# One slot of a hand-written order moved: the scaling of a block's attention output in slot b + 11 in place of b + 12

## The chip, the cores and the metric

One Trainium2 chip, 8 cores, one launch. Each core runs the same program on its own prompt and on two of the sixteen sample streams. The metric is the device time of the slowest core in microseconds (us), the median over executions.

## What is computed

One inference step of a one-layer encoder: RMS norm and an in-projection (1024 to 2304), a gated causal convolution of width 3 beside a sliding-window attention (8 query heads, 2 key/value heads, head dimension 64, chunks of 64, two past chunks and 16 pinned meta rows, learned sinks and a relative bias), an RMS norm of each of the two groups, an out-projection, a squared-ReLU MLP (1024 to 4096 to 1024) and a final norm. The part that matters here is the attention group and its norm:

```python
o = sink_attention(q, k, v, bias, sinks)          # (tokens, 512)
merge = concatenate([rms_norm(y_conv, g_conv), rms_norm(y_attn, g_attn)]) @ w_out
h = h + merge
h = h + square(relu(rms_norm(h) @ w_up)) @ w_down
```

The prompt has 8192 tokens and 16 meta tokens, the sample 2 x 32 tokens for each core.

## The kernel before

**Tiling.** The 64 blocks of 128 prompt tokens are worked in 17 passes: passes 0 to 14 of four blocks, pass 15 of two, pass 16 (`LAST`) of two and the 64 sample tokens as a third. `U0[p]` is the number of a pass's first block, `u = U0[p] + s` the number of block `s`. W_in and W_out stay in SBUF; the MLP's weights stream through a ring of six buffers of 512 KB, 32 pieces for each pass (16 up, 16 down), issued by GpSimd.

**What runs beside what.** After a prologue the loop over `r` runs 32 slots. In slot i TensorE works piece i of the MLP of pass r (`up_piece` in slots 0 to 15, `down_piece` in slots 16 to 31: 16 matmuls of 512 columns each), and just ahead of it the attention items of pass r + 1 that `PLAN[r + 1][i]` lists. After slot 31 come the out-projection of pass r + 1 (`out_proj`) and the in-projection of pass r + 2 (`project`). Attention of pass 0 has no MLP beside it: it runs in the prologue, with weight casts (`PRO_CAST`) and norms of pass 1 (`PRO_NORM`) after some slots.

**The order of the attention items.** `plan(p)` (line 132) writes it by hand. Block s begins in slot b = step x s, with step 6 for passes 0 and 1, 5 for passes 2 to 15 and 8 for `LAST`. For passes 0 to 15 its items stand in these slots:

- `score` k = 0 to 3 in b to b + 3: TensorE forms the scores of two heads in PSUM (lines 606, 608), VectorE adds the bias and takes the negated maximum (1185, 1186, 1192), ScalarE the exponential (936). The score of pair k waits for the exponential of pair k - 2.
- `prob` k in b + 1 to b + 4: VectorE scales the exponentials (1197, 1204, 1211).
- the turn of the probabilities: passes 0 and 1 on TensorE in b + 5 and b + 6 (615), copied out by VectorE (1224); later passes by one DMA transpose of SP's queue (1523) issued behind the last `prob`.
- `value` in b + 8: TensorE multiplies with the values into PSUM tensor `OB` (644, 647); ScalarE squares the output (943), VectorE adds the squares up (1227, 1229).
- `ssqa` in b + 10: TensorE sums over partitions (652), ScalarE takes the logarithm into `LA` (948), VectorE subtracts the convolution group's (1233).
- `scale` in b + 12: ScalarE takes the exponential of `LA` (951), then VectorE multiplies `OB` with it into `YA` (1237) and counts the semaphore `m_ya` up. TensorE has no part in it.

`OB` is one PSUM bank. So `value` of block u waits for `m_ya >= u`, that is until the block before it is scaled (line 626), and it stands in slot b + 13 as counted from that block with step 5, in b + 14 with step 6. The logarithm of block u (946) waits for it too. The out-projection (`out_proj`) waits for every block's `m_ya` too.

**The order within a slot.** TensorE: the items, then the piece. ScalarE: `relu` of the piece's first half (981), the items (`scale` ahead of a later block's `score`), `relu` and square of the second half (981, 985). VectorE: `score` items, the square of the first half (1305), the `prob` items, and last the `att_late` items, among them `scale`. In slots 16 to 31 there is no relu or square. Norms of the next x blocks follow in slots 20, 23, 26 and 29 (`XNORM_SLOT`), and `down_add` (1269) ends VectorE's slots 23 and 31; TensorE needs its banks from slot 24 on. The x block that the norm of slot 23 reads is loaded by GpSimd behind ring piece 27 (`stage_x`, 1414).

Of the kernel before, what the change touches and what calls it, by code (L numbers as in the profile page):

```python
# [50 lines left out]
def build(S_TOK):  # L51
# [52 lines left out]
    LAST = NP - 1  # L104
# [25 lines left out]
    TPP = (0, 1)  # L130

    def plan(p):
        slots = [[] for _ in range(32)]
        step, sp, tr, pv, sq, ya = (5 if p >= len(TPP) else 6, 1, 5, 8, 10, 12) if p < LAST else (8, 2, 8, 12, 14, 15)
        for s in range(NS[p]):
            b = step * s
            for k in range(4):
                slots[b + sp * k].append(("score", s, k))
            for k in range(4):
                slots[b + sp * k + 1].append(("prob", s, k))  # L140
            if p in TPP:
                slots[b + tr].append(("turn", s, 0))
                slots[b + tr + 1].append(("turn", s, 1))
            slots[b + pv].append(("value", s, 0))
            slots[b + sq].append(("ssqa", s, 0))
            slots[b + ya].append(("scale", s, 0))
        slots[4].insert(0, ("ssqc", 0, 0))
        return slots
    PLAN = [plan(p) for p in range(NP)]

    PRO_CAST = {1: 9, 4: 10, 7: 11, 10: 12, 12: 13, 15: 14, 18: 15, 21: 16, 24: 17, 27: 18}
# [1516 lines left out]
```

## Time and profile before

| | us |
|---|---|
| runs: median of 3 (lowest to highest) | 2997.21 (2992.29 to 3375.73) |
| profiled execution, its own time | 2997.1 |
| its span, slowest core (core 1) | 2995.6 |
| spans of the eight cores | 2977.7 to 2995.6 |
| TensorE busy | 2761.3 (92%) |
| VectorE busy | 1506.8 (50%) |
| ScalarE busy | 1283.5 (43%) |
| GpSimd busy | 425.5 (14%) |

The profiled execution's own time is 1.5 us over its span. Its work is read on core 1, the slowest. A pass takes some 170 us in the middle of the run. "Idle before" is the time for which an engine stood still ahead of an instruction, with what released it behind the arrow.

### The profile page before, as it was taken

The numbers are of one execution on the slowest core, as the hardware profiler recorded it, in microseconds if no ns is written. First come the engines' busy times: TensorE is split into PE (matmuls) and PEld (weight loads), VectorE is DVE, ScalarE is ACT, GpSimd is POOL, SyncE is SP. The second block draws the span as 40 slices with busy tenths as digits, with TensorE's granted clock in tenths as the row PEclk, the third lists the DMA queues.
The fourth block names the chain that finished last, engine by engine and source line by source line (L and its number), as shares of the span: only waits on it lengthen the run. The fifth ranks groups of instructions, "written<-read, shape, count | busy, mean of one in ns | idle before, by whom it ended". The sixth has DMA issues, their size and how long they took to land.

```text
span 2995.6 us, 46217 instructions; the slowest of 8 cores (2977.7 to 2995.6 us)
## 1 busy us (share of the span) xinstructions
PE 2761.3 (92%) x13899; PEld 1279.7 (43%) x13899; DVE 1506.8 (50%) x3545; ACT 1283.5 (43%) x3336; POOL 425.5 (14%) x800
## 2 busy tenths in 40 slices
PE   6386999999999999999999999999999999999687
PEld 2133444444444444444444444444444444544443
DVE  4655464563736365462736455373636546352531
ACT  3536254352626344362525445362635435251431
POOL 1001111111111111011111111111111111112111
PEclk9588999999999999999999999999999999999999
DMA  9777656465564646465564646556564646555764
GB/s 211 177 131 218 190 146 170 124 189 140 169 184 145 189 133 168 127 186 157 160 185 132 178 126 181 138 173 174 153 186 136 170 122 185 134 173 144 192 182 137
DMA packets 353984, 487.88 MB, mean 163 GB/s; under 512 B 255160, under 2 KB 255616, under 8 KB 349776
## 3 DMA queue, kind: packets, MB, share of 16 engines
q0 software_dynamic: 111040, 421.49, 46.8%
q1 hardware_dynamic: 242096, 61.28, 12.0%
q10 hardware_dynamic: 608, 2.16, 0.3%
q8 instruction: 119, 1.95, 0.3%
q14 instruction: 121, 0.99, 0.1%
HBM read 391.94 MB, written 51.61 MB: 148 GB/s over the span
## 4 chain that ended last, share of the span: by engine, by line
PE 71%; DVE 13%; DMA 6%; issue 6%; ACT 3%; DVEq 0%; POOL 0%; ACTq 0%; POOLq 0%; SPq 0%
PE p_bank L709 26%; PE p_bank L692 24%; PE p_bank L550 8%; PE p_bank L671 7%; DVE s_REG L1138 3%; DMA s_RT<-xp 3%; DVE s_XH L1279 2%; PE p_bank L606 2%; DVE s_REG L1116 1%; DMA s_REG<-s_REG 1%; PE p_bank L644 1%; DMA s_XH<-wup 1%; ACT s_XB L774 1%; PE p_bank L608 1%; DVE p_bank L1185 1%
## 5 line engine op out<-in xcount | busy, mean ns | idle before, releaser
L692 PE MATMUL p_bank<-s_HNT,s_ring 128*128 128x512 bf16 (+2 forms) x4352 | 937.0, 370 | 18.1 <-ACT s_RT L981 7.4
L709 PE MATMUL p_bank<-s_ring,s_HID 128*128 128x512 bf16 (+1 forms) x4160 | 921.6, 381 | 30.6 <-DVE s_XH L1269 30.6
L709 PEld LDWEIGHTS p_bank<-s_ring,s_HID 128*128 128x128 bf16 (+1 forms) x4160 | 399.9, 98 | 516.2 <-issue 58.3
L692 PEld LDWEIGHTS p_bank<-s_HNT,s_ring 128*128 128x128 bf16 x4352 | 411.8, 98 | 443.9 <-issue 28.6
L550 PE MATMUL p_bank<-s_XNT,s_WIN 128*128 128x512 bf16 (+2 forms) x2448 | 510.1, 370 | 7.9 <-DVE s_YC L1143 6.7
L981 ACT ACTIVATE s_RT<-p_bank 128x512 f32<-128x512 f32 (+2 forms) x544 | 311.5, 574 | 251.6 <-PE p_bank L692 246.3
L550 PEld LDWEIGHTS p_bank<-s_XNT,s_WIN 128*128 128x128 bf16 x2448 | 239.1, 98 | 270.8 <-issue 13.5
L936 ACT ACTIVATE s_REG<-p_bank,s_SM 128x209 f32<-128x209 f32 (+1 forms) x520 | 222.0, 436 | 204.4 <-DVE s_SM L1192 204.4
L1305 DVE TENSOR_TENSOR s_HID<-s_RT 128x512 bf16<-128x512 f32 (+2 forms) x272 | 180.4, 663 | 254.5 <-ACT s_RT L981 254.5
L1486 POOL DMA_DIRECT2D s_ring<-wdn_s x272 | 145.9, 536 | 898.2 <-PE p_bank L709 500.8
L1486 POOL DMA_DIRECT2D s_ring<-wup_s x256 | 135.4, 529 | 677.3 <-PE p_bank L692 410.4
L774 ACT ACTIVATE s_XB<-s_XH 128x1024 bf16<-128x1024 f32 (+1 forms) x69 | 73.0, 1058 | 286.7 <-DVE s_XH L1250 219.7
L1072 DVE TENSOR_SCALAR s_XB<-s_RT,s_ST 128x1024 bf16<-128x1024 f32 (+2 forms) x58 | 43.8, 755 | 301.1 <-ACT s_ST L781 301.1
L1185 DVE TENSOR_TENSOR p_bank<-p_bank,s_BIAS 128x384 f32<-128x384 f32 x256 | 143.6, 561 | 96.9 <-PE p_bank L608 96.5
L1211 DVE TENSOR_SCALAR s_REG<-s_REG,s_SM 128x192 bf16<-128x192 f32 (+1 forms) x520 | 188.3, 403 | 0.0
L985 ACT ACTIVATE s_HID<-s_RT 128x512 bf16<-128x512 f32 (+2 forms) x272 | 165.9, 610 | 25.8 <-ACT s_RT L981 1.1
L1192 DVE TENSOR_REDUCE s_SM<-p_bank 128x2 f32<-128x418 f32 x260 | 153.9, 592 | 28.1 <-DVE p_bank L1186 1.4
L774 ACT ACTIVATE s_XB<-s_RT 128x1024 bf16<-128x1024 f32 (+2 forms) x58 | 61.2, 1056 | 244.8 <-DMA s_RT<-xp 230.6
L1250 DVE SCALAR_TENSOR_TENSOR s_XH<-p_bank,s_SM,s_XH 128x512 f32<-128x512 f32 (+1 forms) x130 | 97.5, 751 | 105.5 <-PE p_bank L671 105.5
L1269 DVE TENSOR_TENSOR s_XH<-p_bank,s_XH 128x512 f32<-128x512 f32 (+1 forms) x130 | 85.5, 687 | 107.1 <-PE p_bank L709 107.1
L671 PE MATMUL p_bank<-s_WOUT,s_YC 128*128 128x512 bf16 (+1 forms) x520 | 134.6, 382 | 0.4 <-DVE s_ring L1091 0.4
L671 PE MATMUL p_bank<-s_WOUT,s_YA 128*128 128x512 bf16 (+1 forms) x520 | 134.3, 381 | 0.0
(147 smaller groups left out, 2036.6 us busy)
## 6 DMA issues: line engine op xcount, KB each, us to landing
s_ring<-wdn_s POOLq DMA_DIRECT2D x272, 512.0 KB, 4.4
s_ring<-wup_s POOLq DMA_DIRECT2D x256, 512.0 KB, 4.6
yp<-s_XH POOLq DMA_DIRECT2D x64, 512.0 KB, 3.1
s_XH<-xp POOLq DMA_DIRECT2D x60, 512.0 KB, 7.8
s_RT<-xp POOLq DMA_DIRECT2D x56, 512.0 KB, 5.1
s_XH<-wup POOLq DMA_DIRECT2D x16, 1024.0 KB, 10.1
s_HID<-win POOLq DMA_DIRECT2D x9, 1024.0 KB, 12.2
wdn_s<-wdn POOLq DMA_DIRECT2D x16, 512.0 KB, 14.0
```

Of the source, the lines that this page charges most:

```text
L550: t = e.matmul(bt[:, 0:T], lhsT=WIN[:, k, 128 * blk:128 * (blk + 1)], rhs=XNT[:, k, 0:T], start=(k == 0), stop=(k == 7))
L671: t = e.matmul(bt[0:n, :], lhsT=lt, rhs=WOUT[:, k, 512 * half:512 * (half + 1)], start=(k == 0), stop=(k == 7))
L692: t = e.matmul(bt[:, 0:T], lhsT=wt[:, k, 128 * a:128 * (a + 1)], rhs=HNT[:, k, 0:T], start=(k == 0), stop=(k == 7))
L709: t = e.matmul(bt[0:n, :], lhsT=hv[:, 4 * q + kc, c0:c0 + n], rhs=wt[:, kc, :], start=(q == 0 and kc == 0), stop=(q == 7 and kc == 3))
L774: e.activation(out=junk[0:n, :], in_=src[0:n, :], func=AF.Square, accum_out=ST[0:n, c:c + 1]).then_inc(m_nss, 1)
L936: t = e.activation(out=PF[i][0:n, g, 0:n_keys(p, s) + 17], in_=sv[:, g, :], func=AF.Exp, bias=NM[i][0:n, g:g + 1], accum_out=DEN[i][0:n, g ...
L981: e.activation(out=RTB[f % 2][:, 0:T], in_=bank[g_no[("up", r, f)] % 4][:, 0:T], func=AF.Relu).then_inc(m_relu, 1)
L985: e.activation(out=hid(r)[:, f, :], in_=RTB[1][:, 0:T], func=AF.Square).then_inc(m_hida, 1)
L1185: e.tensor_tensor(out=sv[:, :, 17:], in0=sv[:, :, 17:], in1=bias, op=ALU.add)
L1211: t = e.tensor_scalar(out=PB5[0:n, k, 0:nch, g, :], in0=PF[i][0:n, g, 17:17 + 64 * nch].rearrange("p (c k) -> p c k", k=64), scalar1=REC[i ...
L1305: e.tensor_tensor(out=hid(r)[:, f, :], in0=RTB[0][:, 0:T], in1=RTB[0][:, 0:T], op=ALU.mult).then_inc(m_hidv, 1)
L1486: e.dma_start(out=ring[w % 6][:], in_=wup_s[i] if i < 16 else wdn_s[i - 16]).then_inc(m_ring[w % 6], 16)
```

## The change

The sixth number of the tuple in `plan` goes from 12 to 11 for all passes but the last. `scale` of a block is put in slot b + 11; its instructions, their operands and their semaphores stay as they are. The tuple of `LAST` stays. With `ya` = 11 a `scale` stands in slots 11, 16, 21 and 26 of passes 2 to 15 (12, 17, 22, 27 before) and in 11, 17, 23 and 29 of passes 0 and 1 (12, 18, 24, 30 before).

```diff
     def plan(p):
         slots = [[] for _ in range(32)]
-        step, sp, tr, pv, sq, ya = (5 if p >= len(TPP) else 6, 1, 5, 8, 10, 12) if p < LAST else (8, 2, 8, 12, 14, 15)
+        step, sp, tr, pv, sq, ya = (5 if p >= len(TPP) else 6, 1, 5, 8, 10, 11) if p < LAST else (8, 2, 8, 12, 14, 15)
         for s in range(NS[p]):
             b = step * s
```

## Rows read from the trace of the kernel before

**Rows 1.** The page: engines' shares, and TensorE's slices with its granted clock
```profile
PE 2761.3 (92%) x13899; PEld 1279.7 (43%) x13899; DVE 1506.8 (50%) x3545; ACT 1283.5 (43%) x3336; POOL 425.5 (14%) x800
...
PE   6386999999999999999999999999999999999687
...
PEclk9588999999999999999999999999999999999999
```

**Rows 2.** Waits of TensorE, us 425 to 2830: total, times, longest
```profile
PE p_bank L709 <- DVE s_XH L1269: 29.0, 14, 3.5
PE p_bank L644 <- DVE s_YA L1237: 21.2, 14, 1.7
PE p_bank L692 <- ACT s_RT L981: 7.4, 6, 2.5
...
PE p_bank L606 <- ACT s_REG L936: 5.0, 14, 1.1
```

**Rows 3.** Who waited for L1237 in the whole run: total, times
```profile
  PE p_bank L644: 21.2, 14
```

**Rows 4.** Timeline of TensorE, slots 12 and 13 of one pass: start, us, what
```profile
1147.09 3.61 PE L692 MATMUL p_bank<-s_HNT,s_ring 128*128 128x512 bf16 x16
1152.28 0.82 PE L644 MATMUL p_bank<-s_REG,s_VBD 128*128 128x256 bf16 x6 [1.58 <-DVE s_YA L1237]
...
1153.58 7.07 PE L692 MATMUL p_bank<-s_HNT,s_ring 128*128 128x512 bf16 x32
```

**Rows 5.** Timeline of ScalarE, VectorE and SP's queue, slots 10 to 12, same pass
```profile
1140.01 1.49 SPq L1523 DMA_TRANSPOSE s_REG<-s_REG  x1
...
1142.70 0.28 DVE L1233 TENSOR_TENSOR s_REG<-s_REG,s_LC 128x128 f32<-128x128 f32 x1
...
1145.26 0.60 ACT L981 ACTIVATE s_RT<-p_bank 128x512 f32<-128x512 f32 x1 [0.82 <-PE p_bank L692]
...
1147.01 0.73 DVE L1211 TENSOR_SCALAR s_REG<-s_REG,s_SM 128x192 bf16<-128x192 f32 x2
...
1147.65 0.56 DVE L1185 TENSOR_TENSOR p_bank<-p_bank,s_BIAS 128x384 f32<-128x384 f32 x1
...
1149.13 0.60 ACT L981 ACTIVATE s_RT<-p_bank 128x512 f32<-128x512 f32 x1 [0.82 <-PE p_bank L692]
1149.62 0.30 ACT L951 ACTIVATE s_REG<-s_REG 128x128 f32<-128x128 f32 x1
...
1149.83 0.69 DVE L1305 TENSOR_TENSOR s_HID<-s_RT 128x512 bf16<-128x512 f32 x1 [0.83 <-ACT s_RT L981]
...
1150.81 0.73 DVE L1211 TENSOR_SCALAR s_REG<-s_REG,s_SM 128x192 bf16<-128x192 f32 x2
...
1151.45 0.68 DVE L1237 TENSOR_TENSOR s_YA<-p_bank,s_REG 128x512 bf16<-128x512 f32 x1
```

**Rows 6.** Timeline of the prologue, around slots 11 and 17 of pass 0
```profile
117.76 0.69 DVE L1224 COPY s_REG<-p_bank 128x1024 bf16<-128x1024 bf16 x1 [1.07 <-PE p_bank L615]
118.04 0.30 ACT L951 ACTIVATE s_REG<-s_REG 128x128 f32<-128x128 f32 x1
...
139.15 0.69 DVE L1224 COPY s_REG<-p_bank 128x1024 bf16<-128x1024 bf16 x1 [1.33 <-PE p_bank L615]
```

**Rows 7.** Timeline of slots 11 and 12 beside pass 1's attention (r = 0)
```profile
294.44 0.68 DVE L1224 COPY s_REG<-p_bank 128x1024 bf16<-128x1024 bf16 x1
295.27 0.44 PE L615 MATMUL p_bank<-s_GFIN,s_REG 128*128 128x128 bf16 x5
```

**Rows 8.** Timeline of TensorE at slot 24, in two passes
```profile
1197.30 3.61 PE L709 MATMUL p_bank<-s_ring,s_HID 128*128 128x512 bf16 x16 [2.05 <-DVE s_XH L1269]
...
1539.81 5.30 PE L709 MATMUL p_bank<-s_ring,s_HID 128*128 128x512 bf16 x16 [3.53 <-DVE s_XH L1269]
```

**Rows 9.** All cores: span and granted clock, slowest and fastest
```profile
core 1: 2995.6 us, clock 0.972
...
core 4: 2977.7 us, clock 0.975
```

## The prediction

> **What bounds the kernel now.** I read the page first. TensorE is busy for 92% of the span and at nine tenths or more in 33 of the 40 slices, with the granted clock at nine tenths or more in them; the others are the first four and the last three [rows 1]. So in the passes in the middle the time is TensorE's own work plus the moments in which it stands still, and a change in the order of ScalarE's and VectorE's work can only move these moments. The second view is the list of TensorE's waits in the stretch from 425 to 2830 us, where the attention of passes 2 to 15 and most of pass 16 runs. Two lines carry it: 29.0 us for VectorE's `down_add` and 21.2 us for the scaling of the block before (line 644 waits for L1237), in 14 waits, the longest 1.7 us [rows 2]. Passes 2 to 15 are 14, so the wait comes once in each of them, 21.2 / 14 = 1.51 us at a time. Asked for L1237 alone, the whole run shows the same 21.2 us and 14 waits, so passes 0 and 1 have none [rows 3].
>
> The third view says where in the pass it stands and why. TensorE ends the 16 matmuls of slot 12 at 1147.09 + 3.61 = 1150.70 us and starts `value` of block 1 at 1152.28, after 1.58 us of idle time ended by L1237 [rows 4]. In slot 12 VectorE did the square of the first half (1149.83, not before the relu that TensorE's own slot 12 feeds), then `prob` (1150.81), then the scaling at 1151.45 for 0.68 us, to 1152.13 [rows 5]. The scaling is last in VectorE's slot, the slot's first half is ready only when TensorE is through half of it, and `value` of the next block stands first in TensorE's slot 13. The other blocks' scalings of these passes fall in slots 17, 22 and 27, where no relu and no square holds VectorE back, and nobody waits for them.
>
> **The change part by part.** No instruction is added or taken away, no DMA is moved, and the order of SP's and POOL's queues is the same. Two instructions for each block (ScalarE's exponential, 0.30 us, and VectorE's product, 0.68 us) go one slot forward.
>
> *Block 0 of passes 2 to 15, slot 12 to 11.* The input is there: the subtraction L1233 of slot 10 ends at 1142.98. ScalarE takes the exponential after the relu of slot 11 (1145.26 + 0.60), so at about 1145.9 to 1146.2. VectorE's `prob` of slot 11 ends at 1147.01 + 0.73 = 1147.74, and the product follows, to about 1148.4 [rows 5]. TensorE wants it at 1150.70 [rows 4]: 2.3 us to spare. The wait of 1.58 us is gone whole, there and, by the same pattern, in the other 13: -21.2 us.
>
> What is late next? First, the score chain of slot 12 on VectorE: L1185 stood at 1147.65 and now starts at about 1148.4, 0.7 us later, so the maximum is ready near 1149.7. ScalarE's exponential for it comes after the relu at 1149.13 to 1149.73 and, before, after L951 as well, which is now out of the way: it starts when it did, at 1149.8 [rows 5]. The square of the first half starts at 1149.83 as before. Second, `value` also waits for the DMA transpose of block 1's probabilities, issued at 1140.01 [rows 5], 10.7 us ahead. Third, the scores of slot 13 wait for an exponential of slot 11, which is late by 0.2 to 0.3 us with over 3 us to spare. I put the cost of all three at nothing; the bounds are 0 and, if one of them came to take the wait's place whole, 21.2 us. I take 0, since each has its margin in the rows.
>
> *Blocks 1 to 3 of these passes.* 17 to 16, 22 to 21 and 27 to 26: VectorE and ScalarE run ahead of TensorE there and none of the scalings is waited for. Cost 0; what a product of 0.68 us could cost at worst, if it stood on TensorE's path, is 14 x 0.68 = 9.5 us for one of the blocks.
>
> *Pass 0, in the prologue.* TensorE is not the bound here; VectorE, ScalarE and their hand-overs are. In slot 11 the scaling now stands ahead of the copy of block 1's turned probabilities (L1224), which ran at 117.76 while ScalarE's exponential came only at 118.04 to 118.34, behind a weight cast. VectorE will wait for it, do 0.68 us, and copy at about 119.2: 1.4 us later. The scaling is then gone from slot 12, which gives 0.7 back on VectorE. Net +0.7 to +1.4. In slot 17 the product fits into an idle time of 1.33 us ahead of the copy at 139.15 and is gone from slot 18: -0.7 [rows 6]. The third and fourth blocks should come out near zero. Sum 0 to +0.7; I take +0.4.
>
> *Pass 1 (r = 0).* In slot 11 the product goes ahead of the copy at 294.44, for which TensorE's second turn, at 295.27, waits as soon as it is delayed [rows 7]: +0.68 at most, I take +0.6. Its other blocks lie in slots where VectorE is idle.
>
> **The sum.** -21.2 + 0.4 + 0.6 = -20.2 us. From the profiled execution's 2997.1 us that is 2976.9; the median of the runs shown is 2997.2, practically the same. Forecast 2977 us, 0.7% faster. That lies within the 2% that a measurement of this kernel can about tell from no change. The stretch from slot 13 on then simply runs earlier with respect to everything before it: ring loads, norms and stores are all released by TensorE's pieces or their followers.
>
> A rule of the Trainium skill bears on what the wait costs. After the wait of 1.58 us the next 32 matmuls of the pass take 7.07 us, 0.22 each, as at the 2.4 GHz level before it; after the wait of 3.53 us at slot 24 of another pass 16 matmuls took 5.30 us, and 3.61 after one of 2.05 [rows 4, 8]. The page "TensorE: Matmul & The Clock Gate", section "What's actually happening", has it that the array's clock falls to half when TensorE has been idle and comes back when it works again. Were that so for these waits too, each would carry the 5.30 - 3.61 = 1.7 us as well and the change would bring 14 x 1.7 = 24 us more; the rows after this wait speak against it.
>
> **The rivals.**
>
> *A. Another wait takes the place, in part.* In slot 13 or 14 TensorE waits for a relu's bank or for an exponential (7.4 and 5.0 us in the list now, [rows 2]), because the stop of 1.58 us also let ScalarE and VectorE catch up. With half of the gain lost the time is 2997.1 - 10.6 + 1.0 = 2987.5; with all lost, 2998. For it: VectorE's slot 12 is full from 1147.65 to 1152.13 [rows 5]. Against it: the product alone, 0.68 us of that, was what ended last, and it leaves this slot.
>
> *B. Slower: the time saved is waited for at slot 24, and the clock falls.* The wait for `down_add` there hangs on the load of an x block (2.05 us in one pass, 3.53 in another). If the load's end did not move with TensorE, the wait would grow by 1.5 us in each pass, to 3.5, where a piece took 5.30 in place of 3.61 [rows 8]: 2997.1 + 1.0 + 14 x 1.7 = 3022 us. It decides from the point where most waits at slot 24 are nearer to 3.53 than to 2.05 us. Against it: the load is issued behind a ring piece that waits for TensorE's slot 21, after the wait that goes.
>
> *C. The product comes no earlier.* If in slot 11 VectorE reached it only in slot 12's time, because ScalarE's exponential hung behind something, the wait would stay: 2997 to 2998. Against it: L1233 is done 2.9 us before the relu ahead of the exponential ends [rows 5].
>
> *D. A fall of the clock behind each of the 14 waits goes with them:* 2976.9 - 24 = 2953.
>
> **How the numbers follow.** Forecast 0.82, A 0.10, B 0.02, C 0.04, D 0.02. Around each case lies the spread between cores: 2977.7 to 2995.6 in one execution [rows 9], of which the slowest counts, and of which nothing in the change is a part; the median of three is known to some 5 to 8 us. That makes the forecast's own range 2969 to 2988. The half-lost case lies at 2987.5, so I end the range at 2992: 2968 to 2992, with under 2 in 10 left out. No case reaches 2% (60 us) on either side: faster 0.01, within 2% 0.98, slower 0.01.
>
> **What would show it right or wrong.** In the waits of TensorE the line L644 for L1237 must be gone or near zero; the lines for L981, L936 and L1269 must stay about as they are. In the timeline of a pass the product must stand in slot 11's time, about 2 us ahead of TensorE's slot 13, and a pass must be 1.5 us shorter. In the prologue TensorE's first matmul of the out-projection comes 0 to 1 us later, and in r = 0 a wait of L615 for L1224 of about 0.6 us appears. I would be wrong if one of the other waits had grown by 10 us or more, or if the waits at slot 24 were near 3.5 us.

## The result, and the profile after

| | before | changed |
|---|---|---|
| ratio changed / before (95% interval) | 1 | 0.9939 (0.9915 to 0.9964) |
| lowest run, us | 2986.27 | 2968.36 |
| median of all 8 runs, us | 3046.49 | 2973.8 |
| span of the profiled execution, slowest core, us | 2995.6 | 2967.8 |
| spans of the eight cores, us | 2977.7 to 2995.6 | 2954.1 to 2967.8 |

The ratio compares undisturbed executions; the two medians don't, since among the eight runs of before four were stretched to 3096 to 3376 us by a slower state of a die that any kernel can fall into. The kernel is 0.6% faster, where 0.7% and 2977 us had been forecast. The ratio applied to the 2997.1 us of the profiled execution gives 2978.8 us (2971.6 to 2986.3).

The page of the changed kernel, with the engines' shares and TensorE's slices and clock, is the first view. It answers to [rows 1]:

```profile
PE   5386999999999999999999999999999999999887
...
PEclk9588999999999999999999999999999999999998
```

In the middle of the rows nothing can be seen: a slice is some 75 us, and the change is worth under 2 us in each pass of 170. The second view is the list of TensorE's waits from 425 us to 2805 (total, times, longest), against [rows 2]:

```profile
PE p_bank L709 <- DVE s_XH L1269: 32.1, 14, 3.9
PE p_bank L692 <- ACT s_RT L981: 6.8, 6, 2.8
PE p_bank L606 <- ACT s_REG L936: 4.9, 14, 1.1
```

The line of L644 for L1237, 21.2 us in 14 waits, is gone. The other three stand at 32.1, 6.8 and 4.9 us where they stood at 29.0, 7.4 and 5.0. The next view is the timeline of all engines in slots 10 to 13 of one pass, with TensorE's rows from its own timeline below it. It answers to [rows 4, 5]:

```profile
1140.67 0.28 DVE L1233 TENSOR_TENSOR s_REG<-s_REG,s_LC 128x128 f32<-128x128 f32 x1
...
1143.23 0.60 ACT L981 ACTIVATE s_RT<-p_bank 128x512 f32<-128x512 f32 x1 [0.82 <-PE p_bank L692]
1143.73 0.30 ACT L951 ACTIVATE s_REG<-s_REG 128x128 f32<-128x128 f32 x1
...
1144.98 0.73 DVE L1211 TENSOR_SCALAR s_REG<-s_REG,s_SM 128x192 bf16<-128x192 f32 x2
1145.07 3.61 PE L692 MATMUL p_bank<-s_HNT,s_ring 128*128 128x512 bf16 x16
...
1145.62 0.68 DVE L1237 TENSOR_TENSOR s_YA<-p_bank,s_REG 128x512 bf16<-128x512 f32 x1
...
1146.22 0.56 DVE L1185 TENSOR_TENSOR p_bank<-p_bank,s_BIAS 128x384 f32<-128x384 f32 x1
...
1147.80 0.69 DVE L1305 TENSOR_TENSOR s_HID<-s_RT 128x512 bf16<-128x512 f32 x1 [0.23 <-ACT s_RT L981]
```

```profile
1148.52 0.82 PE L644 MATMUL p_bank<-s_REG,s_VBD 128*128 128x256 bf16 x6
...
1149.81 7.07 PE L692 MATMUL p_bank<-s_HNT,s_ring 128*128 128x512 bf16 x32
```

The product L1237 follows slot 11's `prob` and ends at 1146.30. TensorE wants it at 1148.52, 2.2 us later, and starts `value` straight behind its matmuls. As counted from TensorE's first matmul of slot 12, the score's chain (L1185) starts 0.6 us later than before, and the square after it (L1305) is not late: the relu of its half sets it.

Measured between TensorE's own marks the gain is larger than the wait shown. Counted from the first matmul of line 578 (slot 4 of every pass), `value` of slot 13 starts at 36.98 us before and at 35.24 after (median over eight cores and eleven passes), 1.74 us earlier, where the view gave 1.58. A mark is the start of one given matmul of the pass, counted in this way. From 45.18 to 75.46 us every mark is 1.74 us earlier, and a pass without a fall of the clock goes from 170.1 to 168.2 us. Most of what is beyond 1.74 comes behind slot 24, where the median wait of the eight cores is 1.74 us in place of 1.81. The 14th of the waits was shorter than the others, 0.57 us, and its mark moves by 0.73.

### The profile page after: what moved, and what is told of

It is laid out like the page before. It is cut to its first block, busy times and chain, and to the rows that moved or that the text cites. A ratio compares the mean times of both kernels' runs of the same rounds, so it can differ in the third digit from the quotient of the medians.

```text
span 2967.8 us, 46217 instructions; the slowest of 8 cores (2954.1 to 2967.8 us)
## 1 busy us (share of the span) xinstructions
PE 2760.7 (93%) x13899; PEld 1281.5 (43%) x13899; DVE 1507.4 (51%) x3545; ACT 1281.9 (43%) x3336; POOL 423.3 (14%) x800
## 3 DMA queue, kind: packets, MB, share of 16 engines
q8 instruction: 119, 1.95, 0.3%
## 4 chain that ended last, share of the span: by engine, by line
PE 73%; DVE 12%; DMA 6%; issue 5%; ACT 3%; DVEq 0%; POOL 0%; ACTq 0%; POOLq 0%; SPq 0%
PE p_bank L709 27%; PE p_bank L692 25%; PE p_bank L550 9%; PE p_bank L671 7%; DVE s_REG L1138 3%; DMA s_RT<-xp 3%; DVE s_XH L1279 2%; PE p_bank L606 2%; DMA s_XH<-wup 1%; DVE s_REG L1116 1%; PE p_bank L644 1%; ACT s_XB L774 1%; PE p_bank L608 1%; DVE s_REG L1132 1%; DVE p_bank L1185 1%
## 5 line engine op out<-in xcount | busy, mean ns | idle before, releaser
L709 PE MATMUL p_bank<-s_ring,s_HID 128*128 128x512 bf16 (+1 forms) x4160 | 924.2, 381 | 33.8 <-DVE s_XH L1269 33.8
L1305 DVE TENSOR_TENSOR s_HID<-s_RT 128x512 bf16<-128x512 f32 (+2 forms) x272 | 180.4, 663 | 246.2 <-ACT s_RT L981 246.2
L1185 DVE TENSOR_TENSOR p_bank<-p_bank,s_BIAS 128x384 f32<-128x384 f32 x256 | 143.4, 560 | 81.6 <-PE p_bank L608 81.1
L1269 DVE TENSOR_TENSOR s_XH<-p_bank,s_XH 128x512 f32<-128x512 f32 (+1 forms) x130 | 85.4, 686 | 108.8 <-PE p_bank L709 108.8
L1397 POOL DMA_DIRECT2D yp<-s_XH x64 | 34.5, 539 | 701.8 <-DVE s_XH L1279 701.8
```

The lines of the kernel that those rows point to most:

```text
L709: t = e.matmul(bt[0:n, :], lhsT=hv[:, 4 * q + kc, c0:c0 + n], rhs=wt[:, kc, :], start=(q == 0 and kc == 0), stop=(q == 7 and kc == 3))
L1185: e.tensor_tensor(out=sv[:, :, 17:], in0=sv[:, :, 17:], in1=bias, op=ALU.add)
L1305: e.tensor_tensor(out=hid(r)[:, f, :], in0=RTB[0][:, 0:T], in1=RTB[0][:, 0:T], op=ALU.mult).then_inc(m_hidv, 1)
```

## Experiments

The marks from line 578 on serve in all of them: in median they are the same on each chip up to slot 23. The first three, the one with the product ahead of `prob` and the tripled product are edits of the kernel before, the one with the product in slot b + 12 and the one a slot further are edits of the changed kernel. Four kernels (block 0 alone, its complement, the product in slot b + 12, and the product ahead of `prob`) ran on another chip, where cores 0 to 3 had stretches of 3 to 7 us with a granted clock of 0.81 (28 to 53 in the passes counted); so times of theirs are read by ratio or by marks. A "fall" below is one to the 1.2 GHz level.

**Block 0 of passes 2 to 15 alone.**

```diff
-            slots[b + ya].append(("scale", s, 0))
+            slots[b + (11 if p >= 2 and s == 0 and p < LAST else ya)].append(("scale", s, 0))
```

> Only block 0 of passes 2 to 15 is scaled in slot b + 11; every other block stays in b + 12. Theory: TensorE's wait in slot 13 of these 14 passes is the whole effect. Then the 14 waits of line 644 for L1237 are gone, `value` of slot 13 starts 1.74 us earlier in the pass (36.98 to 35.24 us behind the pass's line 578, as between the two traces), and the time is that of the changed kernel, ratio to before 0.992 to 0.995. Rival: the other blocks' scalings carry a part (the changed kernel's passes are 1.86 us shorter and not 1.58, the length of the wait). Then the ratio lies nearer to 1, 0.996 or more.

Ratio 0.9932 (0.9909 to 0.9956), that of the whole change. `value` stands at 35.24 us. Its waits of TensorE, 425 to 2830 us, have no line for L1237:

```profile
PE p_bank L709 <- DVE s_XH L1269: 29.6, 14, 3.9
PE p_bank L606 <- ACT s_REG L936: 4.7, 13, 1.0
PE p_bank L692 <- ACT s_RT L981: 4.0, 4, 1.7
```

So 14 of the 62 moved scalings carry all of the gain that can be seen.

**The complement.**

```diff
-            slots[b + ya].append(("scale", s, 0))
+            slots[b + (11 if p < LAST and (p < 2 or s > 0) else ya)].append(("scale", s, 0))
```

> The complement: blocks 1 to 3 of passes 2 to 15 and all blocks of passes 0 and 1 are scaled in b + 11, block 0 of passes 2 to 15 stays in b + 12. Theory: nothing in the middle passes, the 14 waits stay at 21 us in all; passes 0 and 1 cost what the prediction has for them, 1.0 us, or nothing. Ratio 0.999 to 1.001. Rival (other blocks carry a part): 0.995 to 0.998 with the 14 waits still there.

Its time decides nothing: 3011.6 and 3017.9 us stand beside 3000.7 to 3015.6 for the kernel before. The marks do decide: `value` at 36.98, unchanged like every mark up to slot 23, and a median of 170.3 us for a pass. Waits of TensorE in the same stretch:

```profile
PE p_bank L709 <- DVE s_XH L1269: 31.8, 14, 4.2
PE p_bank L644 <- DVE s_YA L1237: 21.1, 14, 1.6
```

**Passes 0 and 1 alone.**

```diff
-            slots[b + ya].append(("scale", s, 0))
+            slots[b + (11 if p < 2 else ya)].append(("scale", s, 0))
```

> Only passes 0 and 1 are scaled in b + 11. The prediction had +0.4 us for pass 0 (bounds 0 and +0.7) and +0.6 for pass 1. Theory: from line 717's first matmul to the first one of the out-projection (line 671) +0.4 us, and a wait of line 615 for L1224 of some 0.6 us in r = 0. Rival: the stretches are bound by the loads of the weights there, so both costs are hidden: the stretches from line 578 of pass 0 to that of pass 1 (138.6 us, median of the cores) and on to that of pass 2 (198.4) stay within the spread of the cores, though the wait may show.

One run took 3001.5 us, beside 2993.2 to 2999.6 for the kernel before, which a single run can't tell from no change. In the prologue the marks are the same on all cores within 0.06 us. From the first `ssqa` (line 652) to the second it is 13.44 us before and 14.12 here, +0.67; from the second to the third 21.38 and 20.78, -0.60; from the third to the fourth no difference. Pass 0 costs 0.07 us up to there; the whole stretch from line 717 to the out-projection, 158 to 163 us over the cores, is too uneven to show it. The whole changed kernel has the same figures, and its timeline around slot 11 shows the +0.67, against [rows 6]:

```profile
116.00 0.30 ACT L951 ACTIVATE s_REG<-s_REG 128x128 f32<-128x128 f32 x1
116.40 0.69 DVE L1237 TENSOR_TENSOR s_YA<-p_bank,s_REG 128x512 bf16<-128x512 f32 x1 [1.74 <-ACT s_REG L951]
117.01 0.68 DVE L1224 COPY s_REG<-p_bank 128x1024 bf16<-128x1024 bf16 x1
117.83 0.69 PE L615 MATMUL p_bank<-s_GFIN,s_REG 128*128 128x128 bf16 x5 [2.63 <-DVE s_REG L1224]
```

VectorE waits 1.74 us for the exponential behind ScalarE's weight cast, and TensorE's second turn waits 2.63 us, where before it waited 1.37. In slot 12 the product is missing and gives half of it back. For pass 1 the timeline of the changed kernel has the wait that was foreseen, where [rows 7] had none, and twice its size:

```profile
293.37 0.44 PE L615 MATMUL p_bank<-s_GFIN,s_REG 128*128 128x128 bf16 x5 [1.16 <-DVE s_REG L1224]
```

But the stretch that holds it, from line 578 of pass 1 to that of pass 2, is 198.4 us before, 198.3 after and 200.0 in this run, with the cores spread from 195 to 201 or 203 in each: what pass 1 costs can't be told from nothing.

**The exponential in slot b + 11, the product in b + 12.**

```diff
+                        for what, s, k in (PLAN[r + 1][slot - 1] if slot and r + 1 < LAST else []):
+                            if what == "scale":
+                                att_late(r + 1, what, s, k)
                         for what, s, k in PLAN[r + 1][slot]:
-                            att_late(r + 1, what, s, k)
+                            if what != "scale" or r + 1 == LAST:
+                                att_late(r + 1, what, s, k)
```

> ScalarE's exponential stays in slot b + 11, VectorE's product goes back to the end of VectorE's slot b + 12 (passes 1 to 15). Theory: the product's place on VectorE is what counts, so the wait comes back whole: 14 waits of line 644 for L1237, 21 us, `value` of slot 13 at 37.0 us behind line 578. Rival: ScalarE's exponential, which stood between relu and the next exponential in slot 12, held the chain, so that part of the wait stays away: under 15 us in all, `value` at 36.5 or earlier.

`value` at 36.98 us, in a run of 3017.7 us, and the wait is back whole:

```profile
PE p_bank L644 <- DVE s_YA L1237: 21.0, 14, 1.6
```

ScalarE's part in the move is worth nothing; the product's place on VectorE is all.

**Slot b + 12 as before, but the product ahead of the slot's `prob`.** In VectorE's loop, in front of the `prob` items (and left out of `att_late`):

```diff
+                        for what, s, k in PLAN[r + 1][slot]:
+                            if what == "scale" and r + 1 < LAST:
+                                att_late(r + 1, what, s, k)
                         for what, s, k in PLAN[r + 1][slot]:
                             if what == "prob":
```

> Scaling stays in slot b + 12, but VectorE does the product ahead of that slot's `prob` items and behind the square of the first half (passes 1 to 15). Theory: the wait is the time by which the product ends after TensorE's slot 12; the product ran at 1151.45 and can run at about 1150.5, when the square is done, so 0.9 of the 1.74 us come back: `value` at about 36.1 us behind line 578 and waits for L1237 of 0.6 to 0.8 us, some 10 us in all. Rival: the slot decides and the order within it does nothing: 37.0 and 21 us; or something else than the product ends the wait: `value` does not move though the product does.

One run took 3000.0 us. `value` stands at 35.97 us, 1.01 us earlier than before and 0.73 later than in the changed kernel:

```profile
PE p_bank L644 <- DVE s_YA L1237: 7.9, 14, 0.6
```

A little more came back than 0.9, and 7.9 us in waits where 10 were expected. The order within the slot is worth over half of the move by a slot.

**The suspected cost three times.**

```diff
                     e.wait_ge(m_ra, u + 1)
+                    for _ in range(2 if s == 0 and 2 <= p < LAST else 0):
+                        step(e.tensor_tensor(out=SQA[:, :, 0:n], in0=OB3[:, :, 0:n],
+                                             in1=LA[:, 0:n].unsqueeze(1).to_broadcast([128, 4, n]), op=ALU.mult))
+                        e.wait_ge(m_dv, n_dv[0])
```

> The kernel before with the suspected cost tripled: for block 0 of passes 2 to 15 VectorE does the product of slot 12 two times more, into a buffer that is free then, ahead of the one that counts (twice 0.7 to 0.8 us with the hand-over). Theory: TensorE's wait in slot 13 is the product's end and nothing else, so `value` moves from 36.98 to 38.4 to 38.6 us behind line 578 and the waits for L1237 grow from 21 to 41 to 44 us. If a wait of about 3 us also lets the clock fall, as at slot 24, some of the 14 passes have a fall at 37 to 41 us, and each costs some 1.7 us more; the wait of 1.58 had none there. Rival: part of the wait is something else that ends near by (the DMA transpose, a bank), which hides a part of the added time: under 38.2 us.

One run took 3042.5 us. `value` moves by 1.59 us, to 38.57, and the waits of TensorE, 425 to 2830 us (the product is line 1241 here), are

```profile
PE p_bank L644 <- DVE s_YA L1241: 43.7, 14, 3.5
PE p_bank L709 <- DVE s_XH L1273: 34.5, 14, 3.8
```

Nothing hides any of it. And the added 1.6 us cost more than themselves: by slot 15 the marks are 3.17 us late in the median pass, 1.59 us in each of the 44 passes without a fall and 3.27 us (median) in the 60 with one. The trace's clock records have a fall to the 1.2 GHz level behind this wait, at 37 to 41 us from the mark, in 60 of 104 passes (13 on each of 8 cores). The timeline of TensorE on core 5 shows a pass with one; in the pass before, after the same wait of 3.17 us, the 32 matmuls took 7.07 us:

```profile
819.91 0.81 PE L644 MATMUL p_bank<-s_REG,s_VBD 128*128 128x256 bf16 x6 [3.17 <-DVE s_YA L1241]
...
820.88 0.53 PE L606 MATMUL p_bank<-s_KBD,s_QT 128*64 128x384 bf16 x2
...
821.38 8.51 PE L692 MATMUL p_bank<-s_HNT,s_ring 128*128 128x512 bf16 x32
```

Here they took 8.51, and the scores ahead of them 0.53 in place of 0.35. That an idle array falls back to half its clock is also what the Trainium skill has in "TensorE: Matmul & The Clock Gate", section "HAM oscillation — how this bites in real kernels"; for the wait of 3.17 us the trace agrees in 60 passes of 104; for that of 1.58 the trace of the kernel before shows no fall in any of 104.

**One slot further.** The tuple's last number 10 for passes 0 to 15.

```diff
-        step, sp, tr, pv, sq, ya = (5 if p >= len(TPP) else 6, 1, 5, 8, 10, 11) if p < LAST else (8, 2, 8, 12, 14, 15)
+        step, sp, tr, pv, sq, ya = (5 if p >= len(TPP) else 6, 1, 5, 8, 10, 10) if p < LAST else (8, 2, 8, 12, 14, 15)
```

> Scaling of passes 0 to 15 in slot b + 10, the slot of the logarithm it needs. Theory: the wait for L1237 is gone at 11 already with 2 us to spare, so nothing more is to be had; but ScalarE's exponential now stands behind VectorE's subtraction of the same slot, ahead of a score's exponential, so ScalarE idles for 0.3 to 1.5 us in each such slot, and TensorE may wait in the next slots for a relu or an exponential. Passes of 168.2 us (no cost) to 169.5; `value` of slot 13 at 35.24 us or up to 1 us later. Rival: there is still a part of the gain at hand, since VectorE's slots 11 and 12 are lighter: under 35.1 us.

`value` at 35.24, the pass mostly 168.0 to 168.6 us: no gain and hardly a cost (one time, 2980.0). The wait was at zero with 2.2 us to spare, and there was nothing more to have.

**The other wait: adds ahead of the norm in slot 23.** On the kernel before (first) and on the changed one (run twice).

```diff
+                    if slot == 23:
+                        down_add(r, 0)
                     if r + 2 < NP and slot in XNORM_SLOT and XNORM_SLOT[slot] < NS[r + 2]:
                         norm("x", r + 2, XNORM_SLOT[slot])
                     if r == 0 and slot + 5 < 16 and slot > 0:
                         cast(13 + slot + 5)
-                    if slot == 23:
-                        down_add(r, 0)
```

> The kernel before, with the same four adds ahead of the norm in slot 23 and the scaling still in b + 12. Theory: the wait in slot 13 and the wait in slot 24 are separate and add up. Then `value` of slot 13 stands at 36.98 us behind line 578, the 14 waits for L1237 stay at 21 us, those for L1269 fall to 13 to 15 us; ratio to before 0.992 to 0.996, and with the scaling moved as well (the run beside this one) 20 to 26 us less. Rival: what is saved at one place is waited for at the other, so that this kernel and the run beside it differ by under 12 us.

> The changed kernel, and in VectorE's slot 23 the four adds of `down_add` (L1269) stand ahead of the norm of the next x block (L1072). Theory: at slot 24 TensorE waits for the first add only, and the add is late because it stands behind a norm that hangs on the x block's load; with the adds ahead, the wait is what an add and its hand-over take, 0.9 to 1.0 us each, 13 to 15 us in all in place of 26 to 34, and TensorE's clock falls behind slot 24's wait hardly ever (in the run of the changed kernel 23 times in 104 passes, 8 cores). Gain over the changed kernel 15 to 20 us, ratio to before 0.986 to 0.990. Rival: the norm, now 2.5 us later, delays the next x block's load and the wait comes back elsewhere: ratio as for the changed kernel or above, 0.993 or more, with larger waits for x blocks' transposes or at slot 31.

> The same kernel as in the run e5_adds_first (scaling in b + 11, the adds of slot 23 ahead of the norm), for a profile and a second comparison. Theory: the gains add up, so a pass of 170.1 us before is 1.74 + 1.95 = 3.7 us shorter, 166.4; no wait for L1237 or L1269 in passes 2 to 15 and no fall of the clock in them; ratio to before 0.978 to 0.983, slowest core at 2925 to 2945 us. Rival: the first comparison's 0.980 was partly chance, since both changes alone give 0.994 and 0.989, together 0.983: 0.983 to 0.987.

On the kernel before the ratio is 0.9887 (0.9869 to 0.9905), and its waits have L1237 as it was and no line for L1269 at all (TensorE, 425 to 2800 us):

```profile
PE p_bank L644 <- DVE s_YA L1237: 21.3, 14, 1.8
PE p_bank L692 <- ACT s_RT L981: 5.5, 5, 2.1
```

The ratio is beyond the 0.992 to 0.996 that I expected, and my expectation of 0.9 to 1.0 us for each wait was wrong. Before, the adds stood behind a norm that waited 2.33 us for ScalarE's part of it:

```profile
1195.81 0.75 DVE L1072 TENSOR_SCALAR s_XB<-s_RT,s_ST 128x1024 bf16<-128x1024 f32 x1 [2.33 <-ACT s_ST L781]
1196.47 2.48 DVE L1269 TENSOR_TENSOR s_XH<-p_bank,s_XH 128x512 f32<-128x512 f32 x4
```

With the adds ahead of it the timeline of slots 23 and 24 shows why the wait goes whole:

```profile
1184.54 7.07 PE L709 MATMUL p_bank<-s_ring,s_HID 128*128 128x512 bf16 x32
1186.29 2.66 DVE L1269 TENSOR_TENSOR s_XH<-p_bank,s_XH 128x512 f32<-128x512 f32 x4
...
1188.87 0.84 DVE L1072 TENSOR_SCALAR s_XB<-s_RT,s_ST 128x1024 bf16<-128x1024 f32 x1
```

TensorE's slot 23 finishes the four banks one after the other, so the first add runs while the slot still goes on, and the 32 matmuls of slots 23 and 24 are one piece of 7.07 us. The marks behind slot 24 are 1.95 us earlier and those ahead of it are where they were.

With both edits the ratio is 0.9799 (0.9784 to 0.9814), and again 0.9798 (0.9722 to 0.9874), with runs down to 2932.4 us; I had expected 0.986 to 0.990 of the first. The marks are 1.74 us early from slot 13 and 3.68 from slot 25 on: the two gains add up. A pass is 166.4 us on all cores. The clock falls go too: behind slot 24's wait there were 12 in 104 passes before, 23 with the change, 15 to 38 in the other kernels that have this wait, and 0 in both kernels without it. Of the waits that are left these are the largest (TensorE, 425 to 2830 us); the two lines that carried [rows 2], 50 us, are gone:

```profile
PE p_bank L644 <- DMA s_REG<-s_REG: 11.6, 2, 9.9
PE p_bank L692 <- ACT s_RT L981: 6.1, 6, 1.8
PE p_bank L606 <- ACT s_REG L936: 4.7, 13, 1.0
```

The 9.9 us for a DMA belong to the last pass, which begins 60 us earlier here: the same wait of 9.9 us stands at 2846.4 us in the kernel before, outside the stretch of [rows 2]. This version beats both kernels by more than the change did. Its whole gain, about 60 us, is more than 14 x 3.7 = 52. In the mean of all cores and passes counted, falls included, a pass is 4.04 us shorter, which makes 57; the rest, with the cores' spread in the last pass, is left open.

## Why the prediction came out as it did

- *Where the wait stands, and that the product last in VectorE's slot makes it:* right. It goes with the product (slot 11), comes back with it (product alone in slot 12), shrinks when it runs earlier in slot 12, and grows when work is put ahead of it. Slots 17, 22 and 27 are worth nothing, as forecast.
- *The term of the wait, -21.2 us:* this is the step that failed, by its size and not by its mechanism. It was priced by the idle time in the list, and measured it is 23.4 us. Between marks it is 1.74 us in a pass whose view has 1.58. The view counts from the modelled end of the last matmul, 1150.70, which is 0.16 us later than the time at which the next one can start (1145.07 to 1148.52 is 3.45 us for a row of 3.61). Over 14 waits that makes 21.2 + 14 x 0.16 = 23.4 us, and the marks themselves move by 13 x 1.74 + 0.73 = 23.4.
- *What is late next, put at 0:* right from slot 13 to slot 23, where every mark is early by the full 1.74 us. The margin of 2.3 us was 2.2.
- *Pass 0, +0.4:* mis-sized too, +0.07. The two terms were +0.7 to +1.4 and -0.7; they measured +0.67 and -0.60. The sum lies at the lower bound: VectorE gave the product's 0.7 back in slot 12, and nearly nothing of ScalarE's delay outlasted it.
- *Pass 1, +0.6:* the wait is there, but with 1.16 us; its effect on the stretch can't be told from the spread of the cores, so whether this term was right stays open.
- *Rival B* (the wait at slot 24 grows and the clock falls): the waits did not grow (26.6 to 33.7 us before, 25.8 to 33.8 after, over the cores and the whole run). There were more falls, 23 for 12, but kernels whose block 0 is scaled in slot 12 had 15, 23 and 30 as well, so this is not shown to be the change's doing; why there were more stays open. Its price for a fall, 1.7 us, holds: from the first matmul of slot 24 to the `ssqa` behind its piece it is 3.45 us in the passes without a fall and 5.14 (median) in those with one.
- *Rivals A and C* are excluded by the marks. *Rival D* is wrong for this wait; behind one of twice its length a fall came in 60 of 104 passes.

The sum, -23.4 + 0.07 and a cost of pass 1 that can't be seen, would have been 2973.8; the ratio's interval has both this and 2977 in it. That 2977 lies so near to 2978.8 is in part luck. The ratio knows the time only to 7 us either way, and the 11 falls more, a term that the sum has not, gave back 11 x 1.7 / 8 = 2.3 us on each core, about what the term of the wait lacked. From line 578 of pass 2 to the out-projection of pass 15, where all 14 waits lie, the mean of the eight cores goes from 2311.3 to 2289.0 us, by 22.3.

## What to carry to other kernels

An engine that is busy for 50% still sets the pace at the one place where its last item of a step is wanted by the first item of the bottleneck's next step: look for a short wait that comes exactly once in each repetition, and try to move the item it hangs on one step forward or ahead of items that nobody is waiting for. Then do the same at the next line of the list; here the order of four adds and a norm in slot 23 was worth more than the slot of the scaling. Price such a wait by the distance between marks of the waiting engine, the same in both traces, and not by the idle time in a list.

## What was not expected of the hardware

A wait of 1.58 us left TensorE's granted clock at the 2.4 GHz level in all of 104 passes of the kernel before, and one of 3.17 us, at the same place, let it fall to 1.2 GHz in 60 of 104. The one fall at this place in the kernel with the adds first came behind a wait of 2.18 us. The waits at slot 24 have many lengths, and in the nine kernels that have them a longer one brought a fall more often: 6 of 580 waits under 2 us, 72 of 184 from 2 to 2.5 us, 65 of 89 from 2.5 to 3 us, and 72 of 83 of 3 us and more. With a fall a wait of 3 us costs half as much again (1.6 to 1.7 us). Whether it comes changes from pass to pass behind the same wait, and kernels with the same code at slot 24 had between 12 and 38 of them in 104 passes.
